# An eight-core decoder trunk: the mixing differences go to POOL, the first norm joins the recurrence's program, its output projection joins the later one, and the recurrence gets another order

## The chip, the cores and the metric

One Trainium2 chip, eight NeuronCores, one sequence of the batch on each; the cores share nothing. Each core has TensorE (PE), VectorE (DVE), ScalarE (ACT), GpSimd (POOL) and SyncE (SP), each with its own queue of instructions in a fixed order. The time is that of the slowest core in microseconds (us) on the device.

## What is computed

A trunk of two layers on x of 2048 tokens by 1024 features. Each layer adds a normed mixer and a normed convolutional feed-forward block to x. Cut to what matters here:

```python
h = rms_norm(x, norm_g[0, 0])
xx = shift_by_one(h) - h                        # the differences
xr, xw, xk, xv, xa, xg = [h + xx * mu[i] for i in range(6)]
r, k, v = xr @ w_rkv[0], xk @ w_rkv[1], xv @ w_rkv[2]
w = -softplus(-(w_decay0 + tanh(xw @ w_decay1) @ w_decay2)) - 0.5
a = sigmoid(a0 + (xa @ a1) @ a2);  g = sigmoid(xg @ g1) @ g2
# a state S (64 x 64) for each of 16 heads, over all tokens:
#   S = S * decay + (S @ a_t) b_t^T + v_t k_t^T ;  y_t = S @ r_t
h = (group_norm(y) + bonus) * g @ w_o_rwkv      # the recurrence's output projection
x = x + rms_norm(h, norm_g[0, 1])
h = conv_ffn(rms_norm(x, norm_g[0, 2]))         # up, conv over 3 tokens, gelu(a) * u, down
x = x + rms_norm(h, norm_g[0, 3])
# second layer: sliding-window attention, then the same feed-forward block
```

## The kernel before

All is held transposed: features on the 128 partitions, eight blocks (c) of 128 features, tokens along the row; four token groups (tg) of 512. One big buffer, the arena, is divided by hand, and all order is written by hand: each engine has a function that issues its instructions in turn and waits on counting semaphores. A call of `run` makes one program block; between blocks all engines meet.

The blocks of before, in order. `setup` loads the constants. `prenorm` loads x (SP, four DMAs), squares it (ACT), sums over features by a matmul with ones (PE), takes the root (ACT), the reciprocal and the scaling into hT (DVE). `lora_weights` loads the low-rank weights and scales them by mu (POOL). Then `rwkv`, the recurrence. It works on 32 units, each one feature block of one token group, in 35 slots (u from -1 to 33): in slot u the projections of unit u+1 are made (`logits`, `key`, `receptance`, `value`, `gate`), the 64 x 64 chunk matrices of unit u and their inverse (`matrices_b`, `matrices_k`, `power` 1 to 5, `inverse` 2 to 6, on DVE `factor`), and four chunk steps of the state of an older pair of units (`step_w`, `step_u`, `step_s`, `step_y`). On ACT `rates`, `key_square` and `decays` prepare unit u+1, and `powers`, `step_w` and `step_u` copy from PSUM. On DVE `step_s` (L883, L887) updates the state in two instructions; `mixed` (L790, L799) makes the differences and the three mixed inputs of the next token group at the end of every eighth slot and once ahead of all slots. On POOL `products` makes four products of unit u+1, `output` (L983, L988) scales the outputs of unit u-3.

`rwkv_out` loads w_o and x again and makes the output projection, for each token group: 64 matmuls (L237), copies (DVE), squares (ACT), ones-matmuls, root, reciprocal, a multiplication by it (POOL, L273) and the update of x (DVE, L255). DVE has the copies of the next group behind the updates of this one. `tail` does the rest: norm of group 0 and 1 (squares on ACT L1388 and POOL, scaling on DVE L1549), the up loop of 44 blocks (PE L1174, bias on ACT L1406, two multiply-adds on DVE, gelu, product on POOL), the down loop, twice for each layer, and between the layers the attention.

Of the kernel before, what the change touches and what calls it, by code (L numbers as in the profile page):

```python
# [21 lines left out]
ASZ = 201664  # L22

# [14 lines left out]
class KB:  # L38
    def __init__(self, nc, es, dram):
# [9 lines left out]
        self.xT = self.f32(OFF_X, 8 * T).rearrange("p (c t) -> p c t", c=8)  # L49
# [85 lines left out]
def setup(k):  # L135
    d = k.d
    d_cst, v_set = k.sem("d_cst"), k.sem("v_set")

    def sp(e, w):
        e.dma_start(out=k.cst[:], in_=d["cst"][:, :]).then_inc(d_cst, 16)  # L140
        e.dma_start(out=k.par[:, 0:NPAR], in_=d["par"][:, :]).then_inc(d_cst, 16)

    def dve(e, w):
        w.wait_ge(d_cst, 32)
        e.tensor_copy(k.cstb[:], k.cst[:])
        e.tensor_scalar(k.par[:, NPAR:NPAR + 48], k.par[:, 64:112], -1.0, 1.0, ALU.mult, ALU.add)
        e.tensor_scalar(k.par[:, NPAR + 48:NPAR + 64], k.par[:, 112:128], 0.5, None, ALU.mult)
        e.tensor_scalar(k.par[:, NPAR + 64:NPAR + 72], k.par[:, 136:144], -2.0, 2.0, ALU.mult, ALU.add)
        e.tensor_scalar(k.par[:, NPAR + 72:NPAR + 80], k.par[:, 144:152], 0.5, None, ALU.mult)
        e.tensor_scalar(k.par[:, NPAR + 80:NPAR + 88], k.par[:, 152:160], 8.0, None, ALU.mult).then_inc(v_set, 1)  # L150
        w.wait_ge(v_set, 1)

    k.run(sp=sp, dve=dve)


def load_x(k, e, w, d_x, free):

    for tg in range(4):
        free(tg)
        e.dma_start(out=k.xT[:, :, tg * 512:(tg + 1) * 512], in_=k.d["x"][tg, :, :, :]).then_inc(d_x[tg], 16)  # L160


def prenorm(k, gvec, tmp_off, inst, load=False):
    k.wreset(tmp_off)
    sq = k.walloc(8 * 512, BF16).rearrange("p (c t) -> p c t", c=8)
    t1 = k.walloc(512, F32)
    rstd = k.walloc(512, F32)
    a_sq, p_ss, a_rt, v_rs, v_h, g_h0 = (k.sem(n) for n in ("a_sq", "p_ss", "a_rt", "v_rs", "v_h", "g_h0"))

    def pool(e, w):  # L170
        for c in range(8):
            ins = e.memset(k.hT[:, c, 0:1], 0.0)
        ins.then_inc(g_h0, 1)
        w.wait_ge(g_h0, inst + 1)

    d_x = [k.sem("d_x%d" % i) for i in range(4)]

    def sp(e, w):
        load_x(k, e, w, d_x, lambda tg: None)

    def act(e, w):
        for tg in range(4):
            g = 4 * inst + tg
            if load:
                w.wait_ge(d_x[tg], 16)
            for c in range(8):
                if g > 0:
                    w.wait_ge(p_ss, 8 * (g - 1) + c + 1)
                e.activation(sq[:, c, :], k.xT[:, c, tg * 512:(tg + 1) * 512], AF.Square).then_inc(a_sq, 1)
            w.wait_ge(p_ss, 8 * g + 8)  # L190
            w.wait_ge(v_rs, g)
            e.activation(t1, k.bank(7), AF.Sqrt, bias=k.eps_rms, scale=1.0 / D).then_inc(a_rt, 1)

    def pe(e, w):
        for tg in range(4):
            g = 4 * inst + tg
            w.wait_ge(a_rt, g)
            for c in range(8):
                w.wait_ge(a_sq, 8 * g + c + 1)
                e.matmul(k.bank(7), k.onesb, sq[:, c, :], start=c == 0, stop=c == 7).then_inc(p_ss, 1)  # L200

    def dve(e, w):
        for tg in range(4):
            g = 4 * inst + tg
            w.wait_ge(a_rt, g + 1)
            if load:
                w.wait_ge(d_x[tg], 16)
            e.reciprocal(rstd, t1).then_inc(v_rs, 1)
            w.wait_ge(v_rs, g + 1)
            for c in range(8):  # L210
                e.scalar_tensor_tensor(k.hT[:, c, 1 + tg * 512: 1 + (tg + 1) * 512], k.xT[:, c, tg * 512:(tg + 1) * 512],
                                       k.pcol(gvec, c), rstd, ALU.mult, ALU.mult).then_inc(v_h, 1)
            w.wait_ge(v_h, 8 * g + 8)

    k.run(pe=pe, act=act, dve=dve, pool=pool, sp=sp if load else None)


class PostNorm:


    def __init__(self, k, off, gvec, inst):
        k.wreset(off)
        self.k, self.gvec, self.inst = k, gvec, inst
        self.o = k.walloc(8 * 512, F32).rearrange("p (c t) -> p c t", c=8)
        self.sq = k.walloc(8 * 512, BF16).rearrange("p (c t) -> p c t", c=8)
        self.t = k.walloc(512, F32)
        self.r = k.walloc(512, F32)
        self.p_pr, self.v_po, self.a_ps, self.p_ps, self.a_pt, self.v_pr, self.g_pm, self.v_px = (
            k.sem(n) for n in ("p_pr", "v_po", "a_ps", "p_ps", "a_pt", "v_pr", "g_pm", "v_px"))

    def pe(self, e, w, wo, src, tg):
        k, P = self.k, self.inst * 4 + tg
        for oc in range(8):
            if 8 * P + oc >= 4:
                w.wait_ge(self.v_po, 8 * P + oc - 3)
            for kk in range(8):
                ins = e.matmul(k.bank(oc % 4), wo[:, kk, oc * 128:(oc + 1) * 128], src[:, kk, :], start=kk == 0, stop=kk == 7)  # L237
            ins.then_inc(self.p_pr, 1)
        w.wait_ge(self.a_pt, P)
        for oc in range(8):  # L240
            w.wait_ge(self.a_ps, 8 * P + oc + 1)
            ins = e.matmul(k.bank(7), k.onesb, self.sq[:, oc, :], start=oc == 0, stop=oc == 7)
        ins.then_inc(self.p_ps, 1)

    def dve(self, e, w, tg):
        k, P = self.k, self.inst * 4 + tg
        for oc in range(8):
            w.wait_ge(self.p_pr, 8 * P + oc + 1)
            e.tensor_copy(self.o[:, oc, :], k.bank(oc % 4)).then_inc(self.v_po, 1)  # L249
        w.wait_ge(self.a_pt, P + 1)  # L250
        e.reciprocal(self.r, self.t).then_inc(self.v_pr, 1)
        for oc in range(8):
            w.wait_ge(self.g_pm, 8 * P + oc + 1)
            x = k.xT[:, oc, tg * 512:(tg + 1) * 512]
            e.scalar_tensor_tensor(x, self.o[:, oc, :], k.pcol(self.gvec, oc), x, ALU.mult, ALU.add).then_inc(self.v_px, 1)  # L255
        w.wait_ge(self.v_px, 8 * P + 8)

    def act(self, e, w, tg):
        k, P = self.k, self.inst * 4 + tg
        w.wait_ge(self.p_ps, P)  # L260
        for oc in range(8):
            w.wait_ge(self.v_po, 8 * P + oc + 1)
            e.activation(self.sq[:, oc, :], self.o[:, oc, :], AF.Square).then_inc(self.a_ps, 1)
        w.wait_ge(self.p_ps, P + 1)
        w.wait_ge(self.v_pr, P)
        e.activation(self.t, k.bank(7), AF.Sqrt, bias=k.eps_rms, scale=1.0 / D).then_inc(self.a_pt, 1)
# [34 lines left out]
def rwkv(k):  # L301
# [100 lines left out]
    def pe(e, w):  # L402
# [1546 lines left out]
```

## Time and profile before

| | us |
|---|---|
| median of 3 runs | 2704.09 |
| lowest and highest run | 2596.8 and 2824.95 |
| the profiled execution | 2601.17 |
| its span on the slowest core (core 6) | 2599.6 |
| the eight cores' spans | 2576.5 to 2599.6 |

| engine | busy us | share of the span |
|---|---|---|
| PE | 2029.0 | 78% |
| DVE | 1643.2 | 63% |
| ACT | 1110.4 | 43% |
| POOL | 1044.2 | 40% |

The profile gives for each instruction its start and its end. A line number is that of the kernel before, shown above. The granted clock (PEclk) is a share of TensorE's full speed. "Idle before" with an arrow is the time in which an engine had nothing to do, and what ended it; time in a wait hurts only where the instruction behind it is on the chain that ends last.

### The profile page before, as it was taken

The numbers are of one execution on the slowest core, as the hardware profiler recorded it, in microseconds if no ns is written. First come the engines' busy times: TensorE is split into PE (matmuls) and PEld (weight loads), VectorE is DVE, ScalarE is ACT, GpSimd is POOL, SyncE is SP. The second block draws the span as 40 slices with busy tenths as digits, with TensorE's granted clock in tenths as the row PEclk, the third lists the DMA queues.
The fourth block names the chain that finished last, engine by engine and source line by source line (L and its number), as shares of the span: only waits on it lengthen the run. The fifth ranks groups of instructions, "written<-read, shape, count | busy, mean of one in ns | idle before, by whom it ended". The sixth has DMA issues, their size and how long they took to land.

```text
span 2599.6 us, 61634 instructions; the slowest of 8 cores (2576.5 to 2599.6 us)
## 1 busy us (share of the span) xinstructions
PE 2029.0 (78%) x23556; PEld 1085.1 (42%) x23840; DVE 1643.2 (63%) x2279; ACT 1110.4 (43%) x1723; POOL 1044.2 (40%) x1052
## 2 busy tenths in 40 slices
PE   2477777777777776264899999996888799999994
PEld 0145445545554555121344444443444344444441
DVE  5466766676667665166677188348577677619824
ACT  3155455545554554011554155323446555324411
POOL 0334345434544453234444065253243264308514
PEclk8689888988988987587899999998999899999997
DMA  4312021202111210320444446511001043446542
GB/s 144 47 36 39 14 39 27 39 14 39 27 27 26 39 27 3 61 102 0 69 74 74 72 74 120 120 33 33 1 1 18 1 70 65 73 73 112 100 79 79
DMA packets 55279, 136.15 MB, mean 52 GB/s; under 512 B 8112, under 2 KB 8112, under 8 KB 54736
## 3 DMA queue, kind: packets, MB, share of 16 engines
q0 software_dynamic: 38320, 99.76, 23.3%
q1 hardware_dynamic: 16672, 32.43, 3.7%
q8 instruction: 196, 3.21, 0.5%
q14 instruction: 91, 0.75, 0.1%
HBM read 223.53 MB, written 8.39 MB: 89 GB/s over the span
## 4 chain that ended last, share of the span: by engine, by line
PE 40%; DVE 4%; issue 3%; ACT 3%; DMA 1%; POOL 1%; DVEq 0%; ACTq 0%; POOLq 0%
PE pp L1174 19%; PE pp L1188 12%; PE pp L1271 2%; PE pp L1251 2%; DMA arena<-w_down 1%; ACT arena L1461 1%; DVE arena L1582 1%; PE pp L1305 1%; DVE arena L1549 1%; PE pp L1291 1%; DVE arena L1588 1%; PE pp L1159 1%; PE pp L1222 1%; POOL arena L1724 1%; DVE arena L1604 1%
## 5 line engine op out<-in xcount | busy, mean ns | idle before, releaser
L1174 PE MATMUL pp<-arena 128*128 128x512 bf16 x2761 | 611.6, 381 | 14.4 <-DVE arena L1549 6.5
L1174 PEld LDWEIGHTS pp<-arena 128*128 128x128 bf16 x2816 | 275.4, 98 | 348.9 <-issue 22.7
L1724 POOL TENSOR_TENSOR arena<-arena 128x1024 bf16<-128x1024 f32 x88 | 220.3, 2503 | 245.8 <-DVE arena L1560 118.9
L1188 PE MATMUL pp<-arena 128*128 128x512 bf16 x1380 | 309.9, 382 | 7.6 <-DMA arena<-w_down 6.1
L1406 ACT ACTIVATE arena<-pp,par_sb 128x1024 f32<-128x1024 f32 x176 | 211.3, 1202 | 240.9 <-PE pp L1174 234.4
L1556 DVE SCALAR_TENSOR_TENSOR arena<-pp,par_sb,arena 128x1023 f32<-128x1023 f32 x176 | 225.2, 1280 | 110.5 <-ACT arena L1406 109.9
L406 PE MATMUL pp<-arena 128*128 128x512 bf16 x645 | 212.5, 436 | 65.9 <-DVE arena L799 32.9
L1558 DVE SCALAR_TENSOR_TENSOR arena<-pp,par_sb,arena 128x1022 f32<-128x1022 f32 x176 | 225.6, 1282 | 18.7 <-DVE arena L1556 0.5
L1188 PEld LDWEIGHTS pp<-arena 128*128 128x128 bf16 x1408 | 138.2, 98 | 175.4 <-issue 11.9
L1577 DVE COPY arena<-pp 128x512 f32<-128x512 f32 x64 | 41.2, 686 | 256.5 <-PE pp L1188 256.5
L973 POOL TENSOR_TENSOR arena<-arena 128x128 f32<-128x128 f32 x128 | 52.8, 413 | 352.1 <-DVE arena L883 352.1
L875 DVE TENSOR_TENSOR arena<-pp,arena 128x512 bf16<-128x512 f32 x160 | 110.4, 690 | 123.8 <-PE pp L550 123.5
L733 ACT ACTIVATE arena<-pp 128x1024 bf16<-128x1024 f32 x128 | 130.7, 1021 | 78.9 <-PE pp L539 76.0
L1417 ACT ACTIVATE arena<-arena 128x512 bf16<-128x512 f32 x64 | 39.3, 629 | 272.2 <-DVE arena L1577 272.2
L1461 ACT ACTIVATE arena<-pp,arena 128x256 bf16<-128x256 f32 x256 | 100.4, 476 | 116.7 <-DVE arena L1604 116.7
L1701 POOL DMA_DIRECT2D arena<-w_up x176 | 99.4, 567 | 104.0 <-PE pp L1174 47.2
L739 ACT ACTIVATE arena<-pp 128x128 bf16<-128x128 f32 x128 | 35.0, 274 | 199.6 <-PE pp L570 199.2
L887 DVE TENSOR_TENSOR arena<-arena 128x128 bf16<-128x128 f32 x128 | 104.5, 817 | 22.2 <-DVE arena L883 22.2
L237 PE MATMUL pp<-arena 128*128 128x512 bf16 x250 | 64.9, 421 | 67.6 <-DVE arena L249 37.7
L539 PE MATMUL pp<-arena 64*64 64x64 bf16 x2560 | 108.3, 202 | 7.6 <-issue 7.5
L1411 ACT ACTIVATE arena<-arena 128x1024 f32<-128x1024 f32 x88 | 92.5, 1051 | 47.1 <-DVE arena L1563 28.7
L1604 DVE TENSOR_REDUCE arena<-pp 128x4 f32<-128x1024 f32 x64 | 78.2, 1221 | 43.8 <-PE pp L1296 43.6
(230 smaller groups left out, 4292.2 us busy)
## 6 DMA issues: line engine op xcount, KB each, us to landing
arena<-w_up POOLq DMA_DIRECT2D x176, 256.0 KB, 4.7
arena<-w_rkv POOLq DMA_DIRECT2D x32, 768.0 KB, 6.7
arena<-w_down POOLq DMA_DIRECT2D x32, 704.0 KB, 7.2
arena<-x SPq DMA_DIRECT2D x8, 2048.0 KB, 23.5
y<-arena SPq DMA_DIRECT2D x32, 256.0 KB, 3.0
arena<-w_q SPq DMA_DIRECT2D x16, 256.0 KB, 3.7
arena<-w_o_rwkv POOLq DMA_DIRECT2D x1, 2048.0 KB, 21.3
arena<-w_kv SPq DMA_DIRECT2D x8, 256.0 KB, 5.9
```

The source lines that it names most:

```text
L406: ins = e.matmul(k.bank(bk), wr[v % 2][:, i, kk, :], mix[i][:, kk, :], start=kk == 0, stop=kk == 7)
L539: ins = e.matmul(AB[hs[h], 512 + n * 64:512 + (n + 1) * 64], X[hs[h], n, :], XT[hs[h], n, :], start=True, stop=True)
L733: e.activation(XX[s % 2].rearrange("p x n s -> p (x n s)"), AB[:, :], AF.Copy).then_inc(a_X, 1)
L875: e.tensor_tensor(out, eight(BC), Tp[s % 2], ALU.add).then_inc(v_T, 1)
L887: e.tensor_tensor(Sb[(n + 1) % 2][:, c:c + 2, :], St, pcs[:, q % 3, :, n:n + 1].to_broadcast([128, 2, 64]), ALU.mult).then_inc(v_Sb, 1)
L1174: ins = e.matmul(pair(hf, n)[:, g * 512:(g + 1) * 512], wup[slot(n)][:, kk, :], hF[hf][:, kk, g * 512:(g + 1) * 512], start=kk == 0, stop= ...
L1188: ins = e.matmul(down_bank(hf, oc, g), wdn[oc % 2][:, kk, :], G[:, kk, g * 512:(g + 1) * 512], start=kk == 0, stop=kk == 21)
L1406: e.activation(cv[n % 4], pair(hf, n), AF.Identity, bias=cb(l, ch), scale=cw(l, 2, ch)).then_inc(a_cv, 1)
L1461: ins = e.activation(Pb[i % 2][:, hh, :], S[i % 2][:, hh * 256:(hh + 1) * 256], AF.Exp, bias=nm[i % 4][:, hh:hh + 1])
L1556: e.scalar_tensor_tensor(C[:, 1:1024], ps[:, 0:1023], cw(l, 1, ch), C[:, 1:1024], ALU.mult, ALU.add).then_inc(v_c1, 1)
L1558: e.scalar_tensor_tensor(C[:, 2:1024], ps[:, 0:1022], cw(l, 0, ch), C[:, 2:1024], ALU.mult, ALU.add)
L1724: e.tensor_tensor(G[:, i, :], cv[b], cv[b + 1], ALU.mult).then_inc(g_G, 1)
```

## The change

`setup`, `prenorm`, `lora_weights` and `rwkv_out` are gone as blocks. The constants, the x loads, the low-rank weights and the first norm are issued inside `rwkv`'s block; the norm takes Ln and Exp on ACT instead of root and reciprocal. The differences go from DVE to POOL (`delta`), two buffers ahead of DVE's multiply-adds. PE, ACT, DVE and POOL have another order in a slot. The load of w_o is issued by POOL in slot 31. The output projection is made at the head of `tail`: 32 blocks in a row (`z_out`) over four banks, copied in turn by DVE and ACT, with squares on ACT, normings on POOL (`z_norm`) and updates on DVE (`z_update`); the last token group's norming and update stand in the first up loop, and the feed-forward norm of groups 2 and 3 in it comes ten blocks (on DVE eight) later, as in the second layer. x lies as (group, block, token) instead of (block, token), and the regions of `tail` have moved.

```diff
 def rwkv(k):
+    def sp(e, w):
+        e.dma_start(out=k.cst[:], in_=d["cst"][:, :]).then_inc(d_cst, 16)
+        e.dma_start(out=k.par[:, 0:NPAR], in_=d["par"][:, :]).then_inc(d_cst, 16)
+        load_x(k, e, w, d_x, lambda tg: None)
...
     def pe(e, w):                       # order in a slot
+            if a: logits(v)
             if b: matrices_b(u)
-            if a: logits(v)
+            if u >= 3: variance(u - 3)
             if a: key(v, 0)
-            if u >= 3: variance(u - 3)
             if ch: step_w(s)
             if a: key(v, 1)
             if a: key(v, 2)
+            if b: matrices_k(u)
             if a: key(v, 3)
-            if b: matrices_k(u)
-            if ch: step_u(s)
             if a: receptance(v, 0)
             if a: receptance(v, 1)
+            if ch: step_u(s)
+            if a: key_norm(v)
             if ch: step_s(s)
             if b: power(u, 1)
             if u >= 3: output_scale(u - 3)
-            if a: key_norm(v)
             if a: receptance(v, 2)
+            if ch: step_w(s + 1)
+            if a: receptance(v, 3)
             if b: power(u, 2)
...
     def act(e, w):
             if b: powers(u, 3)
-            if a: gate(v)
             if ch: step_w(s + 2)
             if b: powers(u, 4)
+            if a: gate(v)
             if ch: step_u(s + 2)
...
     def dve(e, w):
         def mixed(tg):
-            delta(0)
+            w.wait_ge(v_h, 8 * tg + 8)
             for kk in range(8):
-                if kk + 1 < 8:
-                    w.wait_ge(v_mix, 8 * tg + kk)
-                    delta(kk + 1)
-                w.wait_ge(v_xx, 8 * tg + kk + 1)
+                w.wait_ge(g_xx, 8 * tg + kk + 1)
                 for i, mu in enumerate((0, 2, 3)):
                     ins = e.scalar_tensor_tensor(mix[i][:, kk, :], xx[kk % 2], k.pcol(8 + mu, kk), hT[:, kk, cur], ALU.mult, ALU.add)
...
+            if a: scan(v)
             if b: matrices_k(u)
-            if a: scan(v)
             if a: key(v)
+            if ch: step_s(s)
             if u >= 3: normalise(u - 3)
-            if ch: step_s(s)
+            if a: key_norm(v)
             if b: factor(u, 2)
-            if a: key_norm(v)
-            if b: factor(u, 3)
             if a: receptance(v)
             if ch: step_s(s + 1)
+            if b: factor(u, 3)
             if a: key_scale(v)
             if b: factor(u, 4)
+            if ch: step_s(s + 2)
             if b: factor(u, 5)
-            if ch: step_s(s + 2)
...
     def pool(e, w):
+        def delta(tg, kk):
+            w.wait_ge(v_h, 8 * tg + 8)
...
+            if kk >= 2:
+                w.wait_ge(v_mix, 8 * tg + kk - 1)
+            e.tensor_tensor(xx[kk % 2], hT[:, kk, tg * 512:tg * 512 + 512], hT[:, kk, tg * 512 + 1:tg * 512 + 513], ALU.subtract).then_inc(g_xx, 1)
...
-            if u + 2 < NU: weights(u + 2)
             if b: one(u)
             if u >= 3: variance(u - 3)
-            if u >= 3: output(u - 3)
+            if u + 2 < NU: weights(u + 2)
+            if u == NU - 1: out_weights()
             if ch: step_s(s)
             if a: products(v)
+            if u >= 3: output(u - 3)
             if ch: step_s(s + 1)
             if ch: step_s(s + 2)
+            if a and v % 8 == 7 and v < 31:
+                for kk in range(8):
+                    delta(v // 8 + 1, kk)
+            if ch: step_s(s + 3)
             if a: chunk_decay(v)
-            if ch: step_s(s + 3)
...
 def tail(k):
     def pe(e, w):
+        for q in range(32):
+            z_out(q)
+            if q >= 3: z_stat(q - 3)
+            if q == 23: pre_stat(0, 0)
...
     def act(e, w):
+        for q in range(32):
+            if q % 2 == 1: z_copy(q)
+            z_square(q)
+            if q in (10, 18, 26): z_rstd(q // 8 - 1)
+            if 13 <= q < 21: pre_square(0, 0, q - 13)
+            if q == 25: pre_rstd(0, 0)
+            if q >= 24: pre_square(0, 1, q - 24)
...
     def dve(e, w):
+        for q in range(32):
+            if q % 2 == 0: z_copy(q)
+            if 12 <= q < 20: z_update(0, q - 12)
+            if 22 <= q < 30: z_update(1, q - 22)
+            if q >= 26: scaled(0, 0, q - 26)
+        for c in range(6, 8):
+            scaled(0, 0, c)
+        for oc in range(3):
+            z_update(2, oc)
+        for c in range(8):
+            scaled(0, 1, c)
+        for oc in range(3, 8):
+            z_update(2, oc)
...
     def pool(e, w):
-        for c in range(8):
-            e.tensor_tensor(sqs(0, 1, c), X(1, c), X(1, c), ALU.mult).then_inc(g_fsq, 1)
+        for tg in range(3):
+            for oc in range(8):
+                z_norm(tg, oc)
...
     def sp(e, w):
+        load_x(k, e, w, d_x, lambda tg: None)
+        w.wait_ge(v_zx, 24)
```

## Rows read from the trace of the kernel before

**Rows 1.** Windows: stretch, length, busy (count) PE, PEld, DVE, ACT, POOL; clock, DMA share, GB/s
```profile
40.00:60.00 20.00, 3.99 (x8) 0.82 (x8) 19.20 (x22) 5.53 (x10) 0.00 (x0) 0.63 0.00 0
60.00:80.00 20.00, 0.00 (x0) 0.00 (x0) 3.92 (x6) 0.00 (x0) 7.57 (x10) 0.50 0.54 59
109.30:1079.50 970.20, 701.43 (x16529) 464.79 (x16686) 642.29 (x1056) 487.11 (x848) 423.34 (x510) 0.87 0.15 27
1020.00:1080.00 60.00, 25.31 (x572) 20.70 (x572) 15.78 (x33) 12.60 (x32) 19.30 (x28) 0.50 0.01 2
1105.60:1234.60 129.00, 71.94 (x282) 29.81 (x286) 84.11 (x68) 23.89 (x37) 50.02 (x32) 0.76 0.13 49
1260.10:1413.90 153.80, 151.51 (x690) 68.62 (x702) 122.48 (x144) 86.45 (x88) 73.44 (x60) 1.00 0.44 70
2084.90:2241.00 156.10, 153.25 (x698) 69.20 (x710) 128.15 (x149) 88.09 (x89) 83.03 (x70) 1.00 0.43 70
```

**Rows 2.** Timeline (start, length, engine, line, operation), DVE: first and last of 32 scans
```profile
108.95 1.22 DVE L806 TENSOR_TENSOR_SCAN arena<-arena 128x512 f32<-128x512 bf16 x1
...
990.82 1.21 DVE L806 TENSOR_TENSOR_SCAN arena<-arena 128x512 f32<-128x512 bf16 x1
```

**Rows 3.** Timeline: from the recurrence's output projection to the first bias
```profile
1083.84 0.64 POOL L1029 DMA_DIRECT2D arena<-w_o_rwkv  x1 [4.31 <-POOLq L103]
1105.63 16.04 PE L237 MATMUL pp<-arena 128*128 128x512 bf16 x62 [29.68 <-DMA arena<-w_o_rwkv]
...
1251.11 3.57 PE L1174 MATMUL pp<-arena 128*128 128x512 bf16 x8 [4.82 <-DVE arena L1549]
...
1260.08 1.20 ACT L1406 ACTIVATE arena<-pp,par_sb 128x1024 f32<-128x1024 f32 x1 [12.29 <-PE pp L1174]
```

**Rows 4.** Timeline: x loads and the first norm
```profile
8.82 14.10 SPq L160 DMA_DIRECT2D arena<-x  x4
...
40.93 4.26 ACT L189 ACTIVATE arena<-arena 128x512 bf16<-128x512 f32 x8
...
49.44 5.39 DVE L211 SCALAR_TENSOR_TENSOR arena<-arena,par_sb 128x512 bf16<-128x512 f32 x8
```

**Rows 5.** Timeline, DVE: first and last of one mixing
```profile
304.93 1.28 DVE L790 TENSOR_TENSOR arena<-arena 128x512 f32<-128x512 bf16 x2
...
322.83 4.06 DVE L799 SCALAR_TENSOR_TENSOR arena<-arena,par_sb 128x512 bf16<-128x512 f32 x6
```

**Rows 6.** Two lines (ns: least, median, most), and eight of one in the timeline
```profile
L273 POOL TENSOR_TENSOR arena<-arena x32: 1256/1706/1712, 1128.2 to 1231.4; 128x512 f32<-128x512 f32 x32
L255 DVE SCALAR_TENSOR_TENSOR arena<-arena,par_sb x32: 739/1746/1749, 1129.5 to 1233.5; 128x512 f32<-128x512 f32 x32
1158.93 12.51 POOL L273 TENSOR_TENSOR arena<-arena 128x512 f32<-128x512 f32 x8 [18.25 <-DVE arena L251]
```

**Rows 7.** Timeline of one step of the recurrence
```profile
695.19 1.07 PE L511 MATMUL pp<-arena 64*64 64x128 bf16 x16
704.12 0.71 ACT L706 ACTIVATE arena<-arena,cst_sb 128x512 f32<-128x512 f32 x1
705.00 1.07 DVE L887 TENSOR_TENSOR arena<-arena 128x128 bf16<-128x128 f32 x1 [0.17 <-DVE arena L883]
706.81 1.02 ACT L733 ACTIVATE arena<-pp 128x1024 bf16<-128x1024 f32 x1
707.65 1.18 POOL L947 TENSOR_TENSOR arena<-arena 128x512 bf16<-128x512 f32 x1
711.45 1.26 POOL L956 TENSOR_TENSOR arena<-arena 128x512 f32<-128x512 f32 x1
711.46 1.40 DVE L887 TENSOR_TENSOR arena<-arena 128x128 bf16<-128x128 f32 x1 [0.17 <-DVE arena L883]
713.59 1.02 ACT L733 ACTIVATE arena<-pp 128x1024 bf16<-128x1024 f32 x1
722.46 1.07 PE L511 MATMUL pp<-arena 64*64 64x128 bf16 x16
```

More of the change, by code:

```diff
@@ L22 @@
 ASZ = 201664
+OFF_WO = OFF_H + 61440
 class Waits:
@@ L159, in load_x @@
         free(tg)
[L160 to L170, printed above, removed]
-        for c in range(8):
[L172 to L215, printed above, removed]
@@ L218 @@
[L218 to L266, printed above, removed]
-    def pool(self, e, w, tg):
-        P = self.inst * 4 + tg
-        w.wait_ge(self.v_pr, P + 1)
-        w.wait_ge(self.a_ps, 8 * P + 8)
-        for oc in range(8):
-            e.tensor_tensor(self.o[:, oc, :], self.o[:, oc, :], self.r, ALU.mult).then_inc(self.g_pm, 1)
@@ L608, in output_scale, with norm_stat @@
             spread(4, rsx).then_inc(p_rs, 1)
+        def norm_stat(tg):
+            w.wait_ge(v_set, 1)
+            w.wait_ge(a_nl, tg - 1)
+            for c in range(8):
+                w.wait_ge(a_nsq, 8 * tg + c + 1)
+                ins = e.matmul(k.bank(tg % 2), k.onesb, nsq[tg % 2][:, c, :], start=c == 0, stop=c == 7)
+            ins.then_inc(p_ns, 1)
+        for tg in range(4):
+            norm_stat(tg)
         hidden(0, 0)
@@ L751, in output, with norm_square, norm_rstd @@
             e.activation(ysq, BE, AF.Square).then_inc(a_y, 1)
+        def norm_square(tg, c):
+            w.wait_ge(d_x[tg], 16)
+            w.wait_ge(p_ns, tg - 1)
+            e.activation(nsq[tg % 2][:, c, :], X(tg, c), AF.Square).then_inc(a_nsq, 1)
+        def norm_rstd(tg):
+            w.wait_ge(d_cst, 32)
+            w.wait_ge(p_ns, tg + 1)
+            w.wait_ge(v_h, 8 * (tg - 1))
+            e.activation(nr[tg % 2], k.bank(tg % 2), AF.Ln, bias=k.eps_rms, scale=1.0 / D).then_inc(a_nl, 1)
+            w.wait_ge(a_nl, tg + 1)
+            e.activation(nr[tg % 2], nr[tg % 2], AF.Exp, scale=-0.5).then_inc(a_nr, 1)
+        for tg in range(4):
+            for c in range(8):
+                norm_square(tg, c)
+            norm_rstd(tg)
+        w.wait_ge(v_h, 32)
         hidden(0)
@@ L776, in act @@
             if a: key_tokens(v)
+            if a and v % 8 == 7 and v < 31: hidden(v // 8 + 1)
             if ch: output(u - 2)
-            if a and v % 8 == 7 and v < 31: hidden(v // 8 + 1)
     def dve(e, w):
@@ L996, in pool @@
         w.wait_ge(g_S0, 2)
-        weights(0)
+        for kk in range(2, 8):
+            delta(0, kk)
         for u in SLOTS:
@@ L1404, in bias @@
             w.wait_ge(g_G, 22 * H + n // 2 - 1)
+            if l == 0 and hf == 0:
+                w.wait_ge(v_zx, 16)
             w.wait_ge(p_up, N + 1)
@@ L1850, in build @@
         k = KB(nc, es, dram)
-        setup(k)
-        prenorm(k, 0, OFF_W, 0, load=True)
+        for i in range(4):
+            k.sem("d_x%d" % i)
+        k.sem("d_wo")
         before = list(k.sems)
```

316 lines of the change are left out of this document (194 added, 122 removed).

## The prediction, as it went on record before the result

> **What bounds the kernel now.** I read the windows view by stage first, then the timeline of each stage outside the two layers' large loops, then single instructions. In the first up loop TensorE (PE) is busy for 151.5 of 153.8 us [rows 1]; nothing is to be had there. Three other stretches are bound by chains of waits. The start, until the first scan on VectorE (DVE) at 108.95 us [rows 2], does set-up, first norm, low-rank weights and first mixing one after the other. The recurrence has 31 steps from scan to scan, 881.9 us from the first to the last [rows 2]; no engine is full there (PE 701, DVE 642, POOL 423 of 970 us [rows 1]), so the order in which waits meet sets the step. Then PE waits for the load of w_o until 1105.63, and works for 72 of the 129 us after that; the first bias of the up loop comes at 1260.08 [rows 1, 3].
>
> **Start.** Before, the x loads are issued at 8.82 [rows 4], after set-up, and all x is there by 40: the DMA share is 0.00 in 40 to 60 [rows 1]. Now they follow the constants at about 2, so x would be complete at 33. But three low-rank weight loads move from 65 us to the front, on POOL's queue, and they took 0.54 x 20 = 10.8 us of all 16 DMA engines in 60 to 80 [rows 1]; if all of that comes ahead, x is complete at 44. I take 38. After the last group of x come its squares, 4.26, the last matmul and hand-overs, 0.7, Ln and Exp, two more ScalarE (ACT) instructions of that width, 1.3, and eight scalings, 5.39 [rows 4]: 38 + 11.7 = 49.7. Then the first mixing. The low-rank hidden products on PE end inside the mixing. So does the first w_rkv load, issued behind the norm: w_o took 21.8 us from issue to use [rows 3], so 768 of its 2048 KB take some 8 us, an estimate, which would be the price without the mixing as cover.
>
> **Mixing, four times.** Before, DVE makes 8 differences and 24 multiply-adds: 304.93 to 326.89, 22.0 us, of which a multiply-add has 4.06 / 6 = 0.68 [rows 5]. The whole of it is on the path, as the state update behind it and the key projection wait for it. Now POOL makes the differences, two ahead. At first sight 24 x 0.68 = 16.3 stay. But both inputs of the multiply-add lie in SBUF, and the trace has such a pair side by side: DVE's L255, 739 ns alone, takes 1746 beside POOL's L273, and L273 goes from 1256 to 1706; eight of each take 12.51, 1.56 a pair [rows 6]. So one POOL instruction costs DVE's stream 1.56 - 0.68 = 0.88. Two of the eight blocks run free and six meet a difference: 2 x 2.03 + 6 x 2.91 = 21.5, a gain of 0.5. Bounds: 16.3 (no meeting), and 2 x 2.03 + 6 x 3.29 = 23.8 (a whole POOL instruction of 1.26 each time). I take 21.5, from the nearest pair. The Trainium skill (SBUF — State Buffer, section Who interferes with whom) says that a VectorE instruction with two SBUF inputs contends with a GpSimd instruction that reads SBUF, and that one holds the shared port while the other is fully blocked. By that rule a mixing takes 23.8 and the total would be 9 us above mine; by the row a part of the two still overlaps.
>
> So the first scan comes at 49.7 + 21.5 = 71.2 instead of 108.95: **-38** (bounds 33 + 11.7 + 16.3 = 61.0, -48, and 44 + 11.7 + 23.8 = 79.5, -29). The other three mixings: 3 x -0.5 = **-1.5** (-17 to +5).
>
> **The order of a recurrence step.** I follow one step, PE 695.19 to 722.46, 27.3 us, and count from its first PE instruction [rows 7]. Before: DVE normalises y ahead of the first state update, and that update's second instruction (L887, two SBUF inputs) lasts 1.07 beside POOL's output work. The next chunk's W waits for it, and ACT has the copy of W ahead of its copy of the second power; ACT is through with the decays at 704.83, +9.6, and starts that copy only at 706.81, +11.6. POOL's four products start after output, at 707.65, +12.5, and end at 712.71; the second update's L887 waits for them, 711.46 to 712.86, and with it the copy of the fourth power, at 713.59, +18.4 [rows 7].
> Now: the scan stands ahead of the mask of the key matrices. Scan and the instruction behind it take 1.7, the logits ahead of matrices_b bring the scan forward by 1.0: the first power, and the decays behind it on ACT, come 0.7 later, +10.3 for their end. But the first update is done by then (it follows k at once, and POOL has no work beside it), so W's copy, 0.3, and the copy of the second power follow: +10.9, 0.7 earlier. Output now stands behind the products, which start with the decays' end at +10.5, 2.0 earlier, and end at +15.6. That frees the second update; W follows, and with the gate's copy moved behind it the copy of the fourth power comes at +16.6, 1.8 earlier. The rest of the step (value projection, last powers, bonus, tokens) hangs on these two and keeps its length, so the step ends near +25.6, 1.7 earlier. It was one of the longer ones; the mean without mixings is (881.9 - 66) / 31 = 26.3, so I take 1.4: 31 x 1.4 = **-43**. Bounds: the 2.0 of the products in full, -62, and the 0.7 of the later first power without return, +22.
>
> **Output projection in the later program.** The 4.31 us between the programs, to 1083.84 [rows 3], stay. The load of w_o is now issued by POOL three steps before the recurrence ends, where the DMA share is 0.01 [rows 1]: hidden; uncovered it costs the 21.8 us to 1105.63 [rows 3] again. x is loaded again at once by SP and first needed 25 us later: hidden too. Counted from 1083.84: PE does 256 matmuls and 37 for statistics. Cold ones take 3.57 / 8 = 0.45; 62 took 16.04, so behind eleven cold ones (16.04 - 4.95) / 51 = 0.22 [rows 3]: 293 x 0.22 + 11 x 0.23 = 67. Copies alternate between DVE and ACT and PE is four banks ahead of them, so PE does not wait for DVE's updates as it did. What ends later is the third group: ACT's root for it stands behind square 26, at about 61, and POOL's eight normings take 8 x 1.56 = 12.5 beside DVE's updates and scalings [rows 6], to 73.5. DVE then still has the scalings of the second group, 5.4 [rows 4], to about 79.5, and the second half of the first up block and hand-overs take 2.5: first bias at 82, before 1260.08 - 1083.84 = 176.2 [rows 3]. **-94** (bounds -98, if DVE is through with the third group when PE is, and -87, if these eight scalings meet POOL at 0.88 each).
>
> **First layer's up loop.** The last group's normings and updates move into it, as the second layer has them; that layer's loop takes 156.1 against 153.8 [rows 1]: **+2.3**.
>
> Sum, against the profiled execution's 2601.2 us (span 2599.6 and 1.6 around it): -38 - 1.5 - 43 - 94 + 2.3 = -174, **2427 us**. The median of the runs shown, 2704, lies 4% above that execution, their lowest is 2596.8.
>
> **Rivals.**
> Order gives nothing: the waits of a step trade places, and the scan in front of the mask takes back what output gave. For it: the first power is 0.7 later, and no engine was full. Against it: two measured stalls go. 2427 + 43 = 2470.
> Differences never meet the multiply-adds: four mixings of 16.3 instead of 21.5, 2427 - 21 = 2406. For it: no row has POOL reading two 2-byte inputs beside DVE. Against it: [rows 6].
> Output stage bound by DVE and POOL: if each of 24 updates meets a norming and PE waits for the copies queued behind them, 24 x 0.88 = 21 come on the path: 2448. For it: the pairs of [rows 6]; against it: PE's four banks.
> Other side, no faster: PE's clock. It was granted 0.50, the 1.2 GHz level, at the end of the recurrence, where PE worked 25 of 60 us, and 0.87 over the whole [rows 1]. If the recurrence ran at the lower level throughout, its 29 wide matmuls a step would cost 0.45 instead of 0.22 [rows 3]: 6.7 x 31 = 207, 2634 in all. It decides from 174 / 31 = 5.6 us a step. Against it: PE's work gets denser, not thinner.
>
> **Numbers.** Forecast 0.62; order gives nothing 0.18; differences free 0.10; output stage late 0.07; clock 0.03. The first four are faster by over 2%, about what a measurement of this kernel can tell from no change (under 2549): 0.97, of which I keep 0.95, as bad bounds can meet; same 0.03, slower 0.02 for the clock case and worse. Range: below, the forecast with the order at 2.0 a step (-19), the start 10 earlier and 13 from differences that meet nothing, 2385; above, the order at nothing and the start at its late bound, 2479, and the forecast with the 4% by which the runs shown differ, 2427 x 1.04 = 2524: 2385 to 2525.
>
> **What would show it.** First scan near 71 us; the mixing's multiply-adds at 1.4 to 1.75 us where a difference runs; 25 us from scan to scan, with the products right behind the decays; no DMA wait ahead of the first output projection; first bias 82 us after the second program starts; the up loop 2 us longer. The prediction is wrong if x is complete after 45, if steps stay at 26.3 or more, if PE waits for copies in the output stage, or if its clock in the recurrence comes near 0.50.

## The result, and the profile after

The changed kernel took 2486.8 us in the median of its four runs; against the kernel before the ratio is 0.9554 (95% interval 0.9463 to 0.9646), so it is faster by some 4.5%. The forecast was 2427: of the 174 us that it promised some 120 came. Executions in which a die ran longer at a lower granted clock are left out of the ratios and of all times below (the changed kernel's others took 2475 to 2498), and in the profiled one, of 2498 (span 2496.6 us on core 6), cores 6 and 7 were granted 0.83 in the first up loop and took 181 us for it where the other six took 154, so core 5 stands for that loop.

Windows of the changed kernel, core 6 and core 5 (stretch, length, busy (count) PE, PEld, DVE, ACT, POOL; clock, DMA share, GB/s): the recurrence from first to last scan, output stage, first up loop, and that loop on core 5.

```profile
76.60:954.80 878.20, 688.70 (x15502) 429.77 (x15503) 550.48 (x967) 463.06 (x791) 417.16 (x488) 0.89 0.17 30
1043.30:1132.30 89.00, 75.30 (x321) 32.34 (x322) 56.18 (x56) 44.53 (x77) 45.97 (x34) 0.90 0.40 113
1132.30:1313.40 181.10, 181.06 (x704) 75.47 (x702) 126.71 (x150) 86.48 (x87) 78.68 (x64) 0.83 0.39 63
1120.40:1274.30 153.90, 152.35 (x704) 68.58 (x702) 125.65 (x149) 86.70 (x88) 77.03 (x64) 1.00 0.44 73
```

Timeline of the same, core 6: first and last scan, the load of w_o, the first output projection, the first bias. They answer to [rows 2, 3].

```profile
76.61 1.21 DVE L690 TENSOR_TENSOR_SCAN arena<-arena 128x512 f32<-128x512 bf16 x1
...
954.78 1.23 DVE L690 TENSOR_TENSOR_SCAN arena<-arena 128x512 f32<-128x512 bf16 x1 [1.36 <-ACT arena L560]
...
981.15 0.64 POOL L839 DMA_DIRECT2D arena<-w_o_rwkv  x1 [0.41 <-issue]
...
1043.34 3.15 PE L1276 MATMUL pp<-arena 128*128 128x512 bf16 x7 [8.37 <-PEq L104]
...
1132.32 1.21 ACT L1372 ACTIVATE arena<-pp,par_sb 128x1024 f32<-128x1024 f32 x1 [13.79 <-PE pp L1114]
```

Set against [rows 2, 3], on core 6:

| term | forecast | measured |
|---|---|---|
| first scan, 108.95 to 76.6 | -38 | -32 |
| scan to scan, 881.9 to 878.2 (order -43, mixings -1.5) | -44.5 | -4 |
| last scan to first bias, 269.3 to 177.5 | -94 | -92 |
| first up loop, 153.8 to 153.9 (core 5) | +2.3 | 0 |

So the start and the output stage came nearly as worked out, and nearly the whole of the missing time is in the recurrence, where the new order seemed to give nothing. Taken over all eight cores, the 28 steps without a mixing went from 26.2 to 26.4 us, and the three with one from 48.3 to 44.7. Steps of 26.3 or more were one of the signs by which the prediction called itself wrong.

Yet most of the stall that the forecast wanted removed is gone. Waits of PE in the recurrence (engine, what it writes, line, what ended the wait, total us, times, longest), first two of the kernel before (core 3, whose records are complete; L569 is `step_w`, L539 a power):

```profile
PE pp L569 <- DVE arena L887: 57.1, 69, 2.5
PE pp L539 <- issue: 9.6, 7, 2.4
```

and of the changed kernel (core 6):

```profile
PE pp L431 <- DVE arena L771: 13.8, 23, 1.4
PE pp L412 <- issue: 13.7, 9, 3.2
PE pp L400 <- issue: 12.0, 21, 2.6
PE pp L401 <- issue: 7.7, 7, 2.3
PE pp L457 <- issue: 6.7, 3, 3.7
PE pp L447 <- issue: 5.1, 4, 2.0
PE pp L439 <- issue: 4.4, 2, 2.3
```

L431 is `step_w`, which waits for DVE's state update: 13.8 us instead of 57.1. What has grown are the waits ended by "issue": PE waits for no semaphore there, often in the middle of sixteen equal matmuls, up to 3.7 us at a time. One step of the changed kernel, core 6:

```profile
632.74 0.64 PE L373 MATMUL pp<-arena 64*64 64x128 bf16 x16
...
639.17 0.64 POOL L832 DMA_DIRECT2D arena<-w_rkv  x1 [0.29 <-issue]
...
642.95 1.18 POOL L857 TENSOR_TENSOR arena<-arena 128x512 bf16<-128x512 f32 x1 [1.86 <-ACT arena L578]
643.13 1.02 ACT L605 ACTIVATE arena<-pp 128x1024 bf16<-128x1024 f32 x1 [0.15 <-PE pp L401]
...
646.71 0.22 PE L400 MATMUL pp<-arena 64*64 64x64 bf16 x2 [2.06 <-issue]
...
647.39 1.02 ACT L605 ACTIVATE arena<-pp 128x1024 bf16<-128x1024 f32 x1 [2.71 <-PE pp L401]
...
652.13 0.47 PE L412 MATMUL pp<-arena 64*64 64x64 bf16 x9 [1.18 <-issue]
```

Products start at +10.2 and the second power's copy at +10.4, the forecast had +10.5 and +10.9. Then the third power stops half-way for 2.06 us, and all behind it is late. The DMA view of a window around this step (the mean busy share of the 16 DMA engines in tenths, and GB/s, in 40 slices of 632 to 660 us), and from its page the queues of instructions (packets, MB, share of the engines' time):

```profile
DMA  0010000000009499994000000000000000100000
GB/s 0 0 35 0 0 0 0 0 0 12 0 0 140 79 202 211 231 208 88 0 0 0 0 0 0 23 0 0 0 0 0 0 0 0 23 0 0 0 0 0
```
```profile
q8 instruction: 196, 3.21, 0.5%
q14 instruction: 92, 0.75, 0.1%
```

3.21 MB / 196 = 16.4 KB a packet. Counted through the trace's PE records (matmuls, weight loads and the sequencer's own, 50,261 on a core whose records are complete: 196 times 256), the long issue waits stand at one place in every 256 records, and nowhere else: on the complete cores they sum to 50 to 58 us there in the recurrence of the changed kernel, and to 15 to 24 us in the kernel before, while at no other place PE stands for more than 0.1 us without a semaphore. Such a place is passed hardly ever (1 in 100) sooner than 2.2 us after a packet of q8 began. So these are waits for PE's own instructions. And they are long where the DMA engines are full: on core 6, 40 of 54 us of them belong to the 23 packets (of 125) ahead of whose start the engines had been over half busy for 2 us. What fills the engines is the w_rkv load, 768 KB a step. In the kernel before it ran 2.5 to 7.8 us after a step's first PE instruction; the diff puts POOL's `weights(u + 2)` behind `one` and `variance`, and it runs at 7.7 to 13.5, in the powers, where PE issues the most instructions: on core 6, with the load first, 34 to 84 records a us from +7 to +14, and 17 to 28 from +1 to +7.

The start, timeline of the changed kernel, core 6 (answers to [rows 4, 5]):

```profile
35.69 4.27 ACT L628 ACTIVATE arena<-arena 128x512 bf16<-128x512 f32 x8 [0.17 <-DMA arena<-x]
...
41.75 1.04 POOL L918 TENSOR_TENSOR arena<-arena,par_sb 128x512 bf16<-128x512 bf16 x1 [11.35 <-DMA arena<-g]
42.65 13.44 DVE L795 SCALAR_TENSOR_TENSOR arena<-arena,par_sb 128x512 bf16<-128x512 f32 x8 [1.64 <-ACT arena L636]
...
56.01 20.68 DVE L683 SCALAR_TENSOR_TENSOR arena<-arena,par_sb 128x512 bf16<-128x512 f32 x24
...
63.76 1.42 POOL L931 TENSOR_TENSOR arena<-arena 128x512 f32<-128x512 bf16 x1 [1.35 <-DVE arena L683]
66.53 1.42 POOL L931 TENSOR_TENSOR arena<-arena 128x512 f32<-128x512 bf16 x1 [1.35 <-DVE arena L683]
```

x is there by 35.7, earlier than the 38 that I took, and the mixing takes 20.7 (a block every 66.53 - 63.76 = 2.77 us). But the norm's last eight scalings take 13.44 instead of 5.39 [rows 4]: POOL waits until 41.75 for the last low-rank weights and then makes its six multiplications (L918) beside them, to 52.65.

### The profile page after: what moved, and what is told of

Its sections match the earlier page's. It is cut to its first block, busy times and chain, and to the rows that moved or that the text cites. A ratio compares the mean times of both kernels' runs of the same rounds, so it can differ in the third digit from the quotient of the medians.

```text
span 2496.6 us, 61938 instructions; the slowest of 8 cores (2444.6 to 2496.6 us)
## 1 busy us (share of the span) xinstructions
PE 2084.3 (83%) x23840; PEld 1089.5 (44%) x23840; DVE 1543.3 (62%) x2223; ACT 1128.0 (45%) x1754; POOL 1076.3 (43%) x1076
## 3 DMA queue, kind: packets, MB, share of 16 engines
q8 instruction: 196, 3.21, 0.5%
## 4 chain that ended last, share of the span: by engine, by line
PE 46%; DVE 5%; issue 3%; ACT 3%; DMA 1%; POOL 1%; DVEq 0%; ACTq 0%; POOLq 0%
PE pp L1114 21%; PE pp L1128 12%; PE pp L1211 2%; PE pp L1191 2%; PE pp L1276 2%; ACT arena L1427 1%; PE pp L1245 1%; DVE arena L1576 1%; DVE arena L1543 1%; DMA arena<-w_down 1%; PE pp L1231 1%; DVE arena L1582 1%; PE pp L1162 1%; DVE arena L1598 1%; DVE arena L1550 1%
## 5 line engine op out<-in xcount | busy, mean ns | idle before, releaser
L1114 PEld LDWEIGHTS pp<-arena 128*128 128x128 bf16 x2816 | 281.8, 100 | 372.4 <-issue 116.1
L1128 PEld LDWEIGHTS pp<-arena 128*128 128x128 bf16 x1408 | 137.9, 98 | 172.9 <-issue 8.8
L1722 POOL DMA_DIRECT2D arena<-w_up x176 | 99.5, 568 | 104.9 <-PE pp L1114 43.2
L767 DVE TENSOR_TENSOR arena<-pp,arena 128x128 f32<-128x128 f32 x128 | 37.0, 289 | 159.7 <-PE pp L448 158.9
L401 PE MATMUL pp<-arena 64*64 64x64 bf16 x2560 | 110.0, 202 | 8.0 <-issue 7.7
L400 PE MATMUL pp<-arena 64*64 64x64 bf16 x2048 | 93.5, 201 | 24.1 <-issue 12.0
L265 PEld LDWEIGHTS pp<-arena 128*128 128x128 bf16 x768 | 65.4, 107 | 109.7 <-issue 72.8
L401 PEld LDWEIGHTS pp<-arena 64*64 64x64 bf16 x2560 | 93.9, 118 | 33.1 <-issue 33.1
## 6 DMA issues: line engine op xcount, KB each, us to landing
arena<-w_o_rwkv POOLq DMA_DIRECT2D x1, 2048.0 KB, 16.6
```

The costliest lines, as they stand in the source:

```text
L265: ins = e.matmul(k.bank(bk), wr[v % 2][:, i, kk, :], mix[i][:, kk, :], start=kk == 0, stop=kk == 7)
L401: ins = e.matmul(AB[hs[h], 512 + n * 64:512 + (n + 1) * 64], X[hs[h], n, :], XT[hs[h], n, :], start=True, stop=True)
L1114: ins = e.matmul(pair(hf, n)[:, g * 512:(g + 1) * 512], wup[slot(n)][:, kk, :], hF[hf][:, kk, g * 512:(g + 1) * 512], start=kk == 0, stop= ...
L1128: ins = e.matmul(down_bank(hf, oc, g), wdn[oc % 2][:, kk, :], G[:, kk, g * 512:(g + 1) * 512], start=kk == 0, stop=kk == 21)
L1722: e.dma_start(out=wup[slot(n)], in_=d["w_up"][l, chan(n), :, :, :]).then_inc(d_wup[slot(n)], 16)
```

## The experiments

Theory A: the later w_rkv load holds up PE's instructions and takes back what the order gained. Theory B: the order trades waits for waits, and the load has no part in it. The table has the means over the eight cores, from first scan, last scan, first output projection and first bias in the timelines, and in the last column the waits at the one place in 256 records, on the cores with complete records (not counted where there is a dash).

| kernel | first scan | scan to scan | step | mixing step | last scan to output | to first bias | instruction waits |
|---|---|---|---|---|---|---|---|
| before | 106.9 | 877.2 | 26.2 | 48.3 | 114.0 | 154.4 | 15-24 |
| changed | 76.9 | 873.9 | 26.4 | 44.7 | 87.8 | 89.0 | 50-58 |
| load first | 77.5 | 827.1 | 24.9 | 43.2 | 87.3 | 88.8 | 20-22 |
| before, load late | 106.5 | 880.0 | 26.3 | 48.3 | 113.4 | 154.6 | 26-35 |
| old order | 77.3 | 875.2 | 26.2 | 47.0 | 96.5 | 89.0 | 15-19 |
| load later still | 77.1 | 843.5 | 25.5 | 43.6 | 89.1 | 88.6 | 26-36 |
| quarter load, late | 76.9 | 818.5 | 24.7 | 42.5 | 88.7 | 88.9 | 12-18 |
| low-rank on ACT | 73.0 | 820.3 | 24.7 | 43.1 | 87.0 | 88.6 | 17-21 |
| differences on DVE | 76.9 | 829.8 | 24.9 | 44.2 | 87.7 | 89.2 | 18-22 |
| old output stage | 77.2 | 825.7 | 24.9 | 43.1 | 109.1 | 153.6 | - |
| thirds | 78.0 | 825.2 | 24.9 | 42.5 | 92.7 | 89.0 | 19-23 |
| thirds, low-rank on ACT | 73.5 | 821.5 | 24.8 | 42.6 | 93.4 | 89.1 | - |
| late, thirds at once | 78.2 | 863.0 | 26.0 | 44.6 | 92.6 | 89.0 | 44-51 |

**The load first again.**

```diff
+            if u + 2 < NU: weights(u + 2)
             if b: one(u)
             if u >= 3: variance(u - 3)
-            if u + 2 < NU: weights(u + 2)
             if u == NU - 1: out_weights()
```

> The changed kernel, but POOL issues each step's w_rkv load (768 KB) again as the first thing of its slot, as the kernel before did, instead of behind the identity and the variance. Theory A (the load, which now runs 7.7 to 13.5 us into a step instead of 2.5 to 7.8, holds up the fetch of PE's instructions just where PE is densest, and so takes back what the order gained): the normal step falls from 26.6 to about 25.5 us, PE's idle time put down to issue at every 256th instruction falls by some 30 us over the recurrence, total about 2440 against 2475 for the changed kernel. Theory B (the order trades waits for waits, the load has no part in it): steps stay at 26.3 to 26.6, total 2470 to 2480.

Ratio to the kernel before 0.9339 (0.9308 to 0.9369); times 2428 and 2431. One line moved brings some 47 us over the changed kernel. A step of this kernel in the timeline, core 6, then its DMA view (633 to 659 us in 40 slices), then all waits of PE in the recurrence ended by issue that come to 2 us or more, then the window of the recurrence:

```profile
633.20 0.63 PE L373 MATMUL pp<-arena 64*64 64x128 bf16 x16
634.28 0.64 POOL L832 DMA_DIRECT2D arena<-w_rkv  x1
...
643.60 1.02 ACT L605 ACTIVATE arena<-pp 128x1024 bf16<-128x1024 f32 x1 [0.15 <-PE pp L401]
...
649.57 1.02 ACT L605 ACTIVATE arena<-pp 128x1024 bf16<-128x1024 f32 x1
...
658.41 0.35 PE L373 MATMUL pp<-arena 64*64 64x128 bf16 x6
```
```profile
DMA  0100989999601000000000000001000000000000
```
```profile
PE pp L401 <- issue: 5.6, 6, 1.3
PE pp L377 <- issue: 4.1, 3, 2.0
PE pp L447 <- issue: 3.8, 3, 2.1
PE pp L400 <- issue: 2.8, 13, 0.5
```
```profile
77.60:911.60 834.00, 666.06 (x15502) 416.73 (x15503) 563.13 (x966) 463.82 (x791) 418.46 (x488) 0.93 0.18 32
```

The load is over before the powers begin; the second power's copy starts at 643.60 - 633.20 = +10.4, the fourth's at 649.57, +16.4 (forecast +16.6), and the step takes 25.2 (forecast 25.6). Theory A holds in time and in rows. The instruction waits fall by some 33 us, the recurrence by 47: a third of what came back is not in these waits. At least a part of it goes with the granted clock: core 6 was granted 0.93 in the recurrence where the changed kernel had 0.89, and the same 15,502 matmuls kept PE busy for 666 us instead of 689. How much of those 23 us shortened the steps, and whether the clock rose because PE stopped less, no run separates.

**The kernel before with the load late.**

```diff
-            if u + 2 < NU: weights(u + 2)
             if b: one(u)
             if u >= 3: variance(u - 3)
+            if u + 2 < NU: weights(u + 2)
             if u >= 3: output(u - 3)
```

> The kernel before with one line moved: POOL issues the w_rkv load behind the identity and the variance, where the changed kernel has it; all else is as before. Theory A: steps get longer by 0.5 to 1 us, total 2612 to 2628 against 2597 for the kernel before. Theory B: no difference, 2597 within 8 us.

Ratio 1.0039 (1.0002 to 1.0076), 10 us: less than theory A's 15 to 31, and steps longer by 0.1 us instead of 0.5 to 1, so in this order theory A's price did not come. The instruction waits grew by some 12 us, the stretch from scan to scan by 3 (most of them seem to stand where the old order's PE would have waited for something else; that is not shown). So the late load costs 47 us in the new order and 10 or less in the old one.

**The old order with the rest of the change.** The four slot loops are those of the kernel before; the deltas and the load of w_o stay on POOL.

> The changed kernel with the slot orders of the kernel before on PE, ACT, DVE and POOL (so the load is first again); start, differences on POOL and output projection as changed. Theory A: the new order by itself is worth about 1 us a step once the load is out of its way, so this kernel is some 25 to 35 us slower than the changed kernel with the load first, and within 10 us of the changed kernel: 2465 to 2485, steps 26.3. Theory B: the order is worth nothing anywhere, this kernel and the one with the load first come out the same, within 8 us.

Ratio 0.9571 (0.9545 to 0.9597), times 2485 to 2495. Against the load-first kernel that is (0.9571 - 0.9339) x 2600 = 60 us, twice what I expected: the order is worth 1.3 us a step, 3.8 in a mixing step (47.0 to 43.2), and 9 between last scan and output projection. Here too the clock goes along: core 6 was granted 0.90 in this recurrence, against 0.93. And without any new order the changed kernel would have been almost as fast as it is: order and late load together brought 5 to 15 us.

**The load later still.**

```diff
             if ch: step_s(s + 1)
+            if u + 2 < NU: weights(u + 2)
             if ch: step_s(s + 2)
```

> The changed kernel with the w_rkv load issued later still, behind POOL's second state update, so that it runs from about 17 to 23 us into a step, and still lands before the key projection of the next step needs it. Theory A: what counts is what PE does during the load. There PE has the value projection and the last powers, so fetch stalls stay in part: steps 25.8 to 26.5, total 2450 to 2475. Theory B: 2475 within 8 us.

Ratio 0.9453 (0.9421 to 0.9485), times 2454 to 2463. Between the two, as theory A has it: the load's place decides, not its being late.

**A quarter of the load, late.** From the third load on, 192 KB instead of 768 are moved at the changed kernel's place; the projections work with stale weights for the rest.

```diff
-            e.dma_start(out=wr[v % 2].rearrange("p i k f -> p (i k f)"), in_=d["w_rkv"][v % 8, :, :]).then_inc(d_wr[v % 2], 16)
+            n = 3072 if v < 2 else 768
+            e.dma_start(out=wr[v % 2].rearrange("p i k f -> p (i k f)")[:, 0:n], in_=d["w_rkv"][v % 8, :, 0:n]).then_inc(d_wr[v % 2], 16)
```

> The changed kernel with the w_rkv load issued where it issues it, but from the third load on only the first quarter of it (192 of 768 KB) is moved, so the projections use stale weights for the rest. Theory A (the bytes on the DMA engines hold up the fetch of PE's instructions): most of what moving the load brought comes without moving it, steps 25.0 to 25.5, total 2428 to 2445. Theory C (not the bytes but the place of the issue among POOL's work, 0.6 us ahead of its state update and products): steps stay at 26.6, total 2470 to 2480.

Ratio 0.9314 (0.9297 to 0.9330), times 2417 to 2424. Issue, place and waits on POOL are those of the changed kernel; only the transfer is smaller, and the whole loss is gone (the 6 us below the load-first kernel lie within the two intervals). So the place of the issue is not the cause; what the load moves at that place is.

**The low-rank weights scaled on ACT**, behind the norm's last root, and no longer on POOL; on top of the load first.

```diff
     def act(e, w):
...
+        for lo, hi, i in ((0, 64, 1), (64, 128, 4), (128, 288, 5)):
+            for kk in range(8):
+                e.activation(la[:, kk, lo:hi], raw[:, kk, lo:hi], AF.Identity, scale=k.par[:, NPAR + i * 8 + kk:NPAR + i * 8 + kk + 1])
+                ins = e.activation(lb[:, kk, lo:hi], raw[:, kk, lo:hi], AF.Identity, scale=k.par[:, 64 + i * 8 + kk:65 + i * 8 + kk])
```

> The changed kernel with the load first, and the low-rank weights scaled by mu on ACT (48 instructions behind the last root of the norm) instead of on POOL (6 instructions beside the last eight scalings of the norm on DVE). If the eight scalings took 13.4 us instead of 5.4 because of POOL's multiplications beside them: they take 5.4 to 6, the norm ends near 49, the first scan comes near 70 instead of 76 to 78, total 7 us under the load-first kernel, about 2421. If they were late for another reason (the arrival of x), the first scan stays at 76 to 78. If ACT's 48 instructions come on the path of the low-rank products, the first scan is no earlier or later, 2428 to 2435.

Ratio 0.9305 (0.9283 to 0.9326), times 2413 to 2422: the lowest ratio of all, some 55 us under the changed kernel. Timeline, core 6:

```profile
43.27 5.39 DVE L802 SCALAR_TENSOR_TENSOR arena<-arena,par_sb 128x512 bf16<-128x512 f32 x8 [0.54 <-ACT arena L636]
48.57 4.06 DVE L690 SCALAR_TENSOR_TENSOR arena<-arena,par_sb 128x512 bf16<-128x512 f32 x6
53.63 15.85 DVE L690 SCALAR_TENSOR_TENSOR arena<-arena,par_sb 128x512 bf16<-128x512 f32 x18 [1.00 <-POOL arena L930]
73.23 1.23 DVE L697 TENSOR_TENSOR_SCAN arena<-arena 128x512 f32<-128x512 bf16 x1 [3.74 <-ACT arena L560]
```

The eight scalings are back at 5.39 and the norm ends at 48.7 (forecast 49.7), so POOL's multiplications were what stretched them. Of the 7.4 us the first scan keeps 4.5: DVE waits 3.7 us for ACT, which is now behind the low-rank products. The recurrence, where nothing was edited, is shorter too (827.1 to 820.3); what brings that stays open, and as the same recurrence took 825.7 in front of the old output stage, it may in part be scatter. The intervals of the two ratios overlap.

**The differences on DVE again**, on top of the load first.

```diff
             for kk in range(8):
+                if kk + 1 < 8:
+                    w.wait_ge(v_mix, 8 * tg + kk)
+                    delta(kk + 1)
                 w.wait_ge(g_xx, 8 * tg + kk + 1)
```

> The changed kernel with the load first and the differences of the mixed inputs made on DVE again, as before the change. By the forecast's price (24 multiply-adds that contend with POOL, 21.5 us, against 22.0 us with the differences on DVE) each of the four mixings gets 0.5 to 1.5 us longer: total 2430 to 2434 against 2428. If the differences on POOL had met nothing, 4 x 5.7 = 23 us are lost: 2450. If POOL's share of the port made it dearer than it brings: 2424 or less.

Ratio 0.9362 (0.9345 to 0.9379), times 2430 to 2435. A mixing step gets 1.0 us longer (43.2 to 44.2), the first scan does not move. The forecast's 0.5 a mixing was nearly right; the 23 us of differences that meet nothing are not there.

**The old output projection and later program** behind the new recurrence with the load first.

> The start and the recurrence of the changed kernel with the load first, and behind them the output projection and the later program of the kernel before (the x buffer keeps its new layout). If the joined output projection is worth what the timeline says, 92 us less from last scan to first bias and some 3 us given back in the first up and down loops, this one takes 2428 + 88 to 92: 2514 to 2522. If part of that gain came from the recurrence's end, not from the join: 2480 to 2510.

Its one time is 2516.5 us (span 2514.9), so there is no interval. Last scan to output 87.3 to 109.1, and from there to the first bias 88.8 to 153.6: together 87 us of the 92 are the joined stage (w_o loaded ahead, copies and updates rearranged), and the other 5 (114.0 against 109.1) are left for the recurrence.

**The load in thirds.** Each step's load as three of 256 KB, issued first in POOL's slot, behind the variance, and behind the second state update; and the same with the low-rank weights on ACT.

> The changed kernel with each step's w_rkv load cut into three (256 KB each, one projection's weights) that POOL issues at three places: first in its slot, behind the variance, and behind its second state update. If the length of an uninterrupted load decides (theory A as the quarter load left it: 192 KB at the bad place cost nearly nothing), no piece delays an instruction fetch by more than about 2.5 us: steps 24.6 to 24.8, total 2418 to 2426 against 2428 with the whole load first. If every byte costs wherever it falls: two thirds of it now lie in worse places than with the load first, 2435 to 2455.

> The load in three pieces as in the run above, and the low-rank weights scaled on ACT. The two gains lie in different stretches and add: first scan 72 to 74, steps 24.6 to 24.8, total 2408 to 2418. If the pieces bring nothing: 2418 to 2424, as with the low-rank weights on ACT alone.

Ratios 0.9354 (0.9335 to 0.9373) and 0.9341 (0.9318 to 0.9363), against 0.9339 with the whole load first and 0.9305 with that and the low-rank weights on ACT: no gain, and in the second pair 9 us lost. The steps stay at 24.9 and 24.8, and some 6 us more lie between last scan and output projection; why, no run shows. But nothing is lost in the steps either, though the second piece is issued where the changed kernel issues the whole load (+6.3 and +6.4 us) and the third later still. The DMA view of the first of the two, 632 to 660 us, in which a step begins at 635.24:

```profile
DMA  9200000078800003594000010000001018920010
```

Each piece fills the engines for some 2 us, and the instruction waits are 19 to 23 us, as with the load first.

**Thirds, late, one behind the other.** The same three pieces, issued together at the changed kernel's place.

> The changed kernel with its load at its late place, cut into three transfers of 256 KB that are issued one right behind the other: the same bytes in the same stretch, in packets of 2 KB instead of 6 KB. If a fetch is late because it stands behind large packets already handed to its DMA engine, smaller ones let it in sooner: steps 25.3 to 26.0, total 2440 to 2460. If it is late because the engines are full for 6 us whatever the packets are: 2470 to 2480, as the changed kernel; three issues of 0.6 us ahead of POOL's products may add up to 1 us a step, 2500.

Ratio 0.9509 (0.9494 to 0.9524), 2471 to 2476, steps 26.0, instruction waits 44 to 51 us:

```profile
PE pp L412 <- issue: 11.2, 10, 1.8
PE pp L400 <- issue: 8.3, 17, 2.8
PE pp L401 <- issue: 8.3, 7, 2.0
PE pp L447 <- issue: 7.5, 5, 2.7
```

Nearly as the changed kernel: packets of 2 KB instead of 6 KB let the instructions in a little sooner at best (scan to scan 863.0 against 873.9). The same three pieces spread over the step cost nothing. So what counts is that the engines are full for some 5 us on end while PE is dense, and a break in the load takes the harm away as moving it does.

## Why the prediction was right or wrong

**Order of a step: the step that failed, by what it left out.** "31 x 1.4 = -43" followed PE, ACT, DVE and POOL's arithmetic through one step, and each of its marks was met where nothing interfered (+10.9 / 10.4, +16.6 / 16.4, 25.6 / 25.2). It did not cost the one transfer that moved: `weights(u + 2)`, shown in the diff, passed `one` and `variance`, and I gave that move neither a price nor a cover. With it undone the scan-to-scan stretch falls by 50 us (877.2 to 827.1, forecast 44.5), and the total is 2428 where 2427 was forecast. That so small a difference is left is luck: the start's 6 us too little stand against the mixings' gain, and a part of the 50 goes with a granted clock of 0.93 (before 0.89 on core 6, scan to scan), which the forecast had left as it was. In the kernel as changed the move takes back 47 of these 50. The trace of before had the row that would have asked the question: PE's waits ended by "issue" inside `power`, 15 to 24 us with those in other functions.

By the Trainium skill (Runtime: NRT & Kernel Launch, section Instruction fetch mechanics) an engine's instructions are refilled in 16 KiB blocks of 256 instructions over the sequencer's own DMA queue while the current block runs, and crossing a block is "mostly hidden". The trace agrees on the block (16.4 KB, 256 records); hidden it is not here, 50 to 58 us a core beside a load and 12 to 18 with a quarter of it.

**The rival "order gives nothing" (2470)** comes within 5 us of the time and has the wrong mechanism: it said that the waits of a step trade places. They don't; with the load out of the way the same order is 1.3 us a step faster, waits and clock together.

**Start, -38 against -32.** x came earlier than I took, the mixing cost 20.7 for 21.5. The mis-sized term is the eight last scalings, 5.39 forecast and 13.44 measured. I had moved the low-rank loads in the sum, and their multiplications not: they wait for those loads and land beside the scalings. The kind of price that I applied to the mixing was due here as well.

**Mixing, -0.5 each.** On their own the differences on POOL are worth 1.0 in a mixing step (the run with them on DVE). A block takes 2.77 us where the forecast had 2.91. By the Trainium skill's rule for the shared port (SBUF — State Buffer, section Who interferes with whom), where one of the two fully blocks, a block would take 2.03 + 1.26 = 3.29, an estimate from [rows 5, 6]. The trace's 2.77 says that in the mixing a part overlaps, as the row of before had it. The mixing steps of the changed kernel gained 3.6, and most of that is the order, which I had counted for all 31 steps alike.

**Output stage, -94 against -92.** Two misses cancel. The later program starts 4.5 us sooner behind the last scan (1043.3 - 954.8 = 88.5, before 93.0), which is the order's, and the first bias comes 89 us after that start instead of 82. Timeline of the changed kernel, core 6:

```profile
1103.65 12.99 POOL L1785 TENSOR_TENSOR arena<-arena 128x512 f32<-128x512 f32 x8 [6.92 <-ACT arena L1471]
1119.01 6.29 POOL L1785 TENSOR_TENSOR arena<-arena 128x512 f32<-128x512 f32 x4
...
1119.11 9.40 DVE L1543 SCALAR_TENSOR_TENSOR arena<-arena,par_sb 128x512 bf16<-128x512 f32 x8
```

The third group's normings start at +60.3 and end at +73.3 (forecast 61 and 73.5). The eight scalings behind them take 9.40 instead of 5.4 and end at +85.2, as the last group's normings run beside them: the late bound of the forecast, which gave them 7 us more. The w_o load is hidden, no DMA wait stands ahead of the first projection. The join is worth 87 by the run with the old output stage.

**Up loop, +2.3 against 0.1**, and the clock rival did not occur: the recurrence was granted 0.89, against 0.87 over a longer stretch before [rows 1], and 0.93 with the load first.

## What to carry to other kernels

A transfer that is moved in a queue is work that is moved, even where nobody waits for its data: ask which engine issues the most instructions while it runs, and read the waits ended by "issue" inside a run of equal instructions as waits for the instructions themselves. Where a re-ordering moves the time little, look for what moved along with it before believing that waits traded places; one run with that line undone decided it here. When a POOL step is moved, price what it now stands beside in every place, not only in the one that the change is about.

## What the runs showed of the hardware

PE's own instructions come over the DMA engines, in packets of 16.4 KB that serve 256 of its records. A packet took about 1 us to move, and the next 256 records began 2.2 us or more after its start. PE runs 256 small matmuls and weight loads in 4.5 to 8 us in the recurrence, and beside a 768 KB load that fills the engines for 5 to 6 us it stops for up to 3.7 us. At the same place 192 KB cost nothing that the times show, 768 KB in packets of 2 KB cost nearly as much as in packets of 6 KB, and 768 KB in three pieces spread over the step cost nothing. PE is stopped by a transfer whose data it is not waiting for. The recurrence with fewer such stops was granted a higher clock (0.93 against 0.89 on core 6).
